# Scan outputs built in PSUM, wider exponentials in attention, and the last scan chunks evicted by VectorE

**Profile.** How to read it: one execution, slowest core, us unless ns; L and a number is a source line. 1 busy time by engine, 2 the same in 40 slices (tenths; PEclk the granted TensorE clock), 3 DMA queues, 4 the chain that set the end, 5 groups by cost and what they waited for, 6 DMA issues and landing times.

```text
span 891.3 us, 17259 instructions; the slowest of 8 cores (886.9 to 891.3 us)
## 1 busy us (share of the span) xinstructions
PE 799.5 (90%) x5682; PEld 431.4 (48%) x5682; DVE 572.4 (64%) x896; ACT 578.0 (65%) x1047; POOL 241.3 (27%) x265
## 2 busy tenths in 40 slices
PE   2889999999876899999999999999987698999994
PEld 0334455445444565664444445543544455666442
DVE  1488677664788356544868576766478745554486
ACT  3782387745489999993441158765458998998433
POOL 0010000057698100006610000007768610000560
PEclk9899999999979799999999999999986889999998
DMA  7993202200000593008970220320000079100046
GB/s 195 296 211 42 37 1 42 36 25 1 1 1 2 115 242 120 3 2 156 235 160 1 37 36 1 42 36 23 1 1 1 2 161 253 63 2 1 1 169 210
DMA packets 46240, 66.05 MB, mean 74 GB/s; under 512 B 5286, under 2 KB 23258, under 8 KB 46138
## 3 DMA queue, kind: packets, MB, share of 16 engines
q1 hardware_dynamic: 27290, 47.71, 17.7%
q0 software_dynamic: 18000, 16.89, 14.0%
q10 hardware_dynamic: 864, 0.35, 0.2%
HBM read 64.74 MB, written 17.45 MB: 92 GB/s over the span
## 4 chain that ended last, share of the span: by engine, by line
PE 70%; DVE 8%; ACT 8%; issue 6%; POOL 3%; SPq 2%; DMA 2%; DVEq 0%; ACTq 0%; POOLq 0%
PE psa L397 24%; PE psa L760 12%; PE psa L695 9%; PE psa L715 5%; PE psa L649 4%; PE psa L509 4%; PE psa L678 2%; SPq L1486 2%; DMA xT_sb<-xT 2%; PE psa L421 1%; ACT xn_sb L887 1%; DVE xn_sb L1238 1%; PE psa L683 1%; POOL xT_sb L1398 1%; PE psa L492 1%
## 5 line engine op out<-in xcount | busy, mean ns | idle before, releaser
L397 PE MATMUL psa<-xn_sb,ring 128*128 128x512 bf16 (+1 forms) x1112 | 247.9, 379 | 2.0 <-ACT scr_sb L837 1.9
L397 PEld LDWEIGHTS psa<-xn_sb,ring 128*128 128x128 bf16 (+1 forms) x1112 | 107.6, 98 | 129.9 <-issue 9.2
L887 ACT ACTIVATE xn_sb<-psa 128x1024 bf16<-128x1024 f32 (+2 forms) x160 | 138.4, 894 | 8.2 <-PE psa L715 3.5
L1329 POOL DMA_DIRECT2D ring<-w_in x12 | 10.7, 894 | 395.5 <-PE psa L397 244.9
L1081 DVE SCALAR_TENSOR_TENSOR scr_sb<-scr_sb,vec_sb 128x1024 f32<-128x1024 f32 x72 | 92.1, 1284 | 26.3 <-ACT scr_sb L837 21.0
L791 ACT ACTIVATE xn_sb<-xT_sb 128x512 bf16<-128x512 f32 x96 | 58.5, 627 | 77.8 <-DVE xT_sb L1293 70.7
L887 ACT ACTIVATE ring<-psa 128x1024 bf16<-128x1024 f32 (+1 forms) x80 | 71.5, 894 | 3.9 <-PE psa L715 1.5
L695 PE MATMUL psa<-xn_sb,scr_sb 128*128 128x512 bf16 (+1 forms) x240 | 68.3, 366 | 3.6 <-DVE xn_sb L1238 1.1
L695 PE MATMUL psa<-xn_sb,ring 128*128 128x512 bf16 (+1 forms) x240 | 64.3, 346 | 4.4 <-DVE xn_sb L1238 1.8
L1038 DVE SCALAR_TENSOR_TENSOR xn_sb<-xT_sb,vec_sb,scr_sb 128x512 bf16<-128x512 f32 x64 | 48.7, 821 | 30.1 <-ACT scr_sb L800 29.9
L1293 DVE TENSOR_TENSOR xT_sb<-xT_sb,psa 128x512 f32<-128x512 f32 x64 | 43.1, 682 | 33.5 <-PE psa L760 33.5
(11 more groups left out here) (190 smaller groups left out, 1514.1 us busy)
## 6 DMA issues: line engine op xcount, KB each, us to landing
xT_sb<-xT SPq DMA_DIRECT2D x64, 256.0 KB, 12.1
x1T<-xT_sb SPq DMA_DIRECT2D x32, 256.0 KB, 8.4
xT_sb<-x1T SPq DMA_DIRECT2D x32, 256.0 KB, 14.2
outT<-xT_sb SPq DMA_DIRECT2D x32, 256.0 KB, 2.8
yT_sb<-w_in SPq DMA_DIRECT2D x8, 512.0 KB, 14.2
ring<-w_in POOLq DMA_DIRECT2D x4, 1024.0 KB, 17.4
ring<-w_in POOLq DMA_DIRECT2D x4, 768.0 KB, 8.6
ring<-w_out POOLq DMA_DIRECT2D x2, 1024.0 KB, 20.5
```

The source lines that it names most:

```text
L397: ins = pe.matmul(ps[psi][0:m, :], lhsT=W(s, kc, c0, m), rhs=XN(tb, kc), start=kc == 0, stop=kc == 7)
L887: act.activation(out=PT(p)[:, 0:w], in_=psa[:, scores_in(p):scores_in(p) + w], func=AF.Exp, scale=scale).then_inc(*p_act.did(l, p))
```

**Timings so far.**

| | us |
|---|---|
| median of 3 runs | 892.15 (890.76 to 893.15) |
| the profiled execution, its own time | 893.0 |
| its span on core 2, the slowest | 891.3 |
| spans of the 8 cores | 886.9 to 891.3 |
| mean granted clock of TensorE, over the cores | 0.957 to 0.969 |

**Computes.**

```python
SEQ, SSD_CHUNK, SSD_HEADS, SSD_HEAD_DIM, SSD_STATE = 2048, 128, 6, 64, 128     # 16 chunks

def ssd_chunked(xh, dt, a, bh, ch):
    ...
    scores = jnp.einsum('bclhn,bcshn->bhcls', cc, bc) * segsum_exp(a_cs)
    y_diag = jnp.einsum('bhcls,bcshp->bclhp', scores, xd)
    decay_states = jnp.exp(a_cs[..., -1:] - a_cs)
    states = jnp.einsum('bclhn,bhcl,bclhp->bchpn', bc, decay_states, xd)
    ...                                       # prev: the state before each chunk, by a scan over chunks
    y_off = jnp.einsum('bclhn,bchpn,bhcl->bclhp', cc, prev, jnp.exp(a_cs))
    return (y_diag + y_off).reshape(b, s, h, p)

# then y = y + xh * d_skip;  y = y * silu(s_z);  RMS norm over each of two groups of 192

def causal_block_attention(q_nope, q_rope, k_nope, k_rope, v):
        ...
        pr = jax.nn.softmax(jnp.where(mask, sc, -jnp.inf), axis=-1).astype(v.dtype)
        return jnp.einsum('bhqk,bkhd->bqhd', pr, v)
```

**Modification.** In the scan the off product goes to bank 5 or 6 by turns, VectorE scales it in place there, and TensorE adds the diagonal product to the same bank; VectorE then adds the bank to the skip term in SBUF (y2), so the GpSimd addition is gone. MT of the next chunk is built ahead of the eviction and of y2. Chunks 12 to 15 are evicted by VectorE too. In attention the steps hold up to three key tiles, 1536 columns in three banks (two such buffers, banks 0 to 5), and the whole diagonal is one step of 1280; the product with the values has one bank, 7. Buffers of queries and exponentials have new places, and the sides new steps.

```diff
         def szs(qb):
-            return xn[:, qb * 4096:qb * 4096 + 3072].bitcast(F32).rearrange("p (t e) -> p t e", e=384)
+            return xn[:, sz_at(qb):sz_at(qb) + 3072].bitcast(F32).rearrange("p (t e) -> p t e", e=384)
         def PT(p):
-            if p % 3 == 2:
-                return MC2["PT2"]
-            o = (2 + p % 3) * 4096 + 3072
-            return xn[:, o:o + 1024]
+            return ring[0][:, 2048:3584] if p % 3 == 2 else xn[:, 3072 + p % 3 * 8192:4608 + p % 3 * 8192]
...
         def turn_bank(c):
-            return 3 if c < 14 else (6, 5)[c - 14]
-
-        by_vector = (1, 3, 5, 7, 9, 11)
+            return 3 if c < 14 else (6, 7)[c - 14]
+
+        by_vector = (1, 3, 5, 7, 9, 11, 12, 13, 14, 15)
...
             qb = blocks[bi][1]
-            full = [(bi, [(kt, 0, 0), (kt + 1, 0, 512)], 1024) for kt in range(0, 4 * qb, 2)]
+            full = []
+            for k, n in ((), ((0, 2), (2, 2)), ((0, 3), (3, 3), (6, 2)), ((0, 3), (3, 3), (6, 3), (9, 3)))[qb]:
+                full.append((bi, [(k + j, 0, 512 * j) for j in range(n)], 512 * n))
             k = 4 * qb
-            return full + [(bi, [(k, 0, 0), (k + 1, 128, 512)], 896), (bi, [(k + 2, 256, 0), (k + 3, 384, 256)], 384)]
+            return full + [(bi, [(k, 0, 0), (k + 1, 128, 512), (k + 2, 256, 1024), (k + 3, 384, 896)], 1280)]
         P = [x for bi in range(len(blocks)) for x in steps_of(bi)]
         place = [i for bi in range(len(blocks)) for i in range(len(steps_of(bi)))]
         last_of = {x[0]: p for p, x in enumerate(P)}
-        small = [p for p, x in enumerate(P) if x[2] == 384]
-        wide = [p for p, x in enumerate(P) if x[2] > 384]
-        issued_at = {p: wide[max(k - 2, 0)] for k, p in enumerate(wide) if k >= 1}
-        issued_at[0] = issued_at[1] = -1
-        for j, p in enumerate(small):
-            if j >= 1:
-                issued_at[p] = max(issued_at[p - 1], small[j - 1])
         def scores_in(p):
-            return 7 * 512 if p in small else wide.index(p) % 2 * 1024
+            return p % 2 * 1536
...
                     ins.then_inc(*ssd_mm.did(l, c, "S"))
                     if c >= 1:
-                        on.wait_ge(*y_dve.at(l, c - 1, "y1" if c >= 2 else "Sb"))
-                        if c == 1:
-                            on.wait_ge(*cz_act.at(l, 14))
+                        on.wait_ge(*y_dve.at(l, c - 1, "Sb"))
+                        on.wait_ge(*(y_dve.at(l, c - 2, "y2") if c >= 2 else cz_act.at(l, 14)))
                         for g in range(2):
-                            ins = pe.matmul(ps[5][:, g * 192:(g + 1) * 192], lhsT=CT(g, c * 128),
-                                            rhs=Sb[:, g * 192:(g + 1) * 192], start=True, stop=True)
+                            ins = pe.matmul(ps[6 - i][:, g * 192:(g + 1) * 192], lhsT=CT(g, c * 128),
+                                            rhs=Sb[:, g * 192:(g + 1) * 192], start=g == 0, stop=False, skip_group_check=True)
                         ins.then_inc(*ssd_mm.did(l, c, "off"))
                     if c + 1 < 16:
                         group_scores(l, c + 1)
                     on.wait_ge(*mt_ok.at(l, c))
-                    on.wait_ge(*(prep_ok.at(l, *preps[5]) if c == 0 else y_dve.at(l, c - 1, "y2")))
+                    on.wait_ge(*(prep_ok.at(l, *preps[5]) if c == 0 else y_dve.at(l, c, "y1")))
                     for h in range(6):
-                        ins = pe.matmul(ps[6][:, h * 64:(h + 1) * 64], lhsT=MY["MT%d" % i][:, h * 128:(h + 1) * 128],
-                                        rhs=XD(c)[:, h * 64:(h + 1) * 64], start=True, stop=True)
+                        ins = pe.matmul(ps[6 - i][:, h * 64:(h + 1) * 64], lhsT=MY["MT%d" % i][:, h * 128:(h + 1) * 128],
+                                        rhs=XD(c)[:, h * 64:(h + 1) * 64], start=c == 0 and h == 0, stop=True, skip_group_check=True)
                     ins.then_inc(*ssd_mm.did(l, c, "diag"))
                 def values(kt):
-                    on.wait_ge(*(v_act.at(l, kt - 1) if kt > 10 else cz_act.at(l, 15)))
-                    pe.matmul(ps[2][:, 0:384], lhsT=kvn[:, kt * 128:(kt + 1) * 128], rhs=wkv[:, :], start=True,
+                    on.wait_ge(*(mt_ok.at(l, 15) if kt == 15 else v_act.at(l, kt - 1) if kt > 10 else cz_act.at(l, 15)))
+                    pe.matmul(ps[4 if kt == 15 else 2][:, 0:384], lhsT=kvn[:, kt * 128:(kt + 1) * 128], rhs=wkv[:, :], start=True,
                               stop=True).then_inc(*v_mm.did(l, kt))
...
                     for kt in values_at(c):
                         values(kt)
+                values(15)
                 on.wait_ge(*dl_ok.at(l, 15))
+                on.wait_ge(*v_act.at(l, 14))
                 scores_qk(l, 0)
-                on.wait_ge(*y_dve.at(l, 15, "S"))
-                scores_qk(l, 1)
-                values(15)
                 turn1(l, 13)
                 turn1(l, 14)
+                on.wait_ge(*yv_ok.at(l, 13))
+                on.wait_ge(*v_act.at(l, 15))
+                scores_qk(l, 1)
+                turn1(l, 15)
...
                     bi, parts, w = P[p]
                     h, qb = blocks[bi]
-                    if place[p] == 0 and bi >= 2:
-                        on.wait_ge(*yc_ok.at(l, bi - 2, "n"))
+                    if place[p] == 0 and bi >= 1:
+                        on.wait_ge(*yc_ok.at(l, bi - 1, "n"))
                     if p == 0:
                         on.wait_ge(*v_one.at(l))
-                    if p == 2:
-                        on.wait_ge(*yb_ok.at(l, 15))
-                    for kt, q0, c0 in parts:
+                        on.wait_ge(*yv_ok.at(l, 15))
+                    for kt, q0, c0 in sorted(parts):
                         for t in range(q0 // 128, 4):
                             c = c0 + t * 128 - q0
-                            ins = pe.matmul(ps[4 + bi % 2][:, t * 66:t * 66 + 65], lhsT=PT(p)[:, c:c + 128], rhs=VA(kt, h),
+                            ins = pe.matmul(ps[7][:, t * 66:t * 66 + 65], lhsT=PT(p)[:, c:c + 128], rhs=VA(kt, h),
                                             start=kt == 0 and t == 0, stop=kt == 4 * qb + t, skip_group_check=True)
                     ins.then_inc(*pv_mm.did(l, p))
                 for p in range(len(P)):
                     on.wait_ge(*p_act.at(l, p))
-                    if p == 0:
-                        pv(p)
-                        on.wait_ge(*yb_ok.at(l, 13))
-                        on.wait_ge(*v_act.at(l, 15))
-                    for n in range(p, len(P)):
-                        if issued_at[n] == p:
-                            scores_qk(l, n)
-                    if p >= 1:
-                        pv(p)
+                    if p + 2 < len(P):
+                        scores_qk(l, p + 2)
+                    pv(p)
                     for x in side_at(P[p][0], place[p]):
                         if x[0] == "t":
                             turn(l, x[1])
                         else:
                             prep(l, x)
-                    if p == 0:
-                        turn1(l, 15)
...
                 w = P[p][2]
                 on.wait_ge(*qk_mm.at(l, p))
-                if p >= 3 and issued_at[p] < p - 2:
-                    on.wait_ge(*pv_mm.at(l, p - 3))
                 act.activation(out=PT(p)[:, 0:w], in_=psa[:, scores_in(p):scores_in(p) + w], func=AF.Exp,
...
             def attention(l):
-                probs(l, 2)
-                for j in range(3):
-                    out(l, 15, j)
-                for p in range(3, len(P)):
+                for p in range(2, len(P)):
                     probs(l, p)
...
                 for c in range(16):
-                    y = Y[c % 2]
+                    y = ps[6 - c % 2][:, 0:384]
                     on.wait_ge(*ssd_mm.at(l, c, "S"))
...
                             dve.tensor_tensor(out=Sb, in0=Sf, in1=ps[7][:, 0:384], op=ALU.add).then_inc(*y_dve.did(l, c, "Sb"))
                         dve.tensor_tensor(out=Sf, in0=Sf, in1=ps[7][:, 0:384], op=ALU.add).then_inc(*y_dve.did(l, c, "S"))
-                        if c >= 3:
-                            on.wait_ge(*g_ok.at(l, c - 2, "y"))
-                        dve.tensor_tensor(out=h6(y), in0=h6(ps[5][:, 0:384]), in1=b6(SM["ecs"], c),
-                                          op=ALU.mult).then_inc(*y_dve.did(l, c, "y1"))
+                        dve.tensor_tensor(out=h6(y), in0=h6(y), in1=b6(SM["ecs"], c), op=ALU.mult).then_inc(*y_dve.did(l, c, "y1"))
                     else:
                         dve.tensor_copy(out=Sf, in_=ps[7][:, 0:384]).then_inc(*y_dve.did(l, c, "S"))
-                    if c - 4 in by_vector:
-                        on.wait_ge(*y_turn.at(l, c - 4))
-                        dve.tensor_tensor(out=yT[:, 2 * S_LEN:5 * S_LEN].rearrange("p (j t) -> p j t", j=3)[:, :, (c - 4) * 128:(c - 3) * 128],
-                                          in0=ps[turn_bank(c - 4)][:, 0:384].rearrange("p (j t) -> p j t", j=3),
```

(67 more changed lines are left out.)

**Outcome.** Run time went up by 5.9%.

The changed kernel takes 946.4 us (median), the kernel before 892.15 us: a ratio of 1.0589 with a 95% interval of 1.057 to 1.0608, slower by 54 us. 886 us were forecast. The ratio compares fast runs alone; two of the five runs of the changed kernel, 963.3 and 1047.0 us, are of a slower state of the chip, and the median of the other three is 945.8 us. The profiled execution has a span of 943.9 us on its slowest core, 4, where the one before had 891.3 us on core 2.

A forecast was written before the change was run, and what follows sets the result against it. The prediction took ScalarE to bound attention, with TensorE nearly level. Gains of 5 (attention) and 4 (tail) less 6 (scan) made 3 us a layer, 6 in all: 886 us, with 8 in 10 between 873 and 898.

The forecast's parts named there:

- Attention is set by ScalarE, and 42 fewer exponentials in a layer are worth 5 us: In attention: ScalarE sets the time; exponentials fall from 20 to 13 a head, taken as 5 us less a layer.
- The gain by fewer exponentials, 3.5 to 6.7 us a layer: In attention: each exponential dropped saves its small gap, 0.08 to 0.16 us, making 3.5 to 6.7 us a layer.
- The tail: Between scan and attention: evictions move to VectorE and a GpSimd pass leaves the last chunk's path, 4 us less a layer.
- The scan: In the scan: TensorE's queue behind y1 delays the next Sb, its part doubling at half clock; 6 us a layer lost.
- Taking GpSimd's addition away gives nothing back in the scan: In the scan: one GpSimd pass fewer in each chunk gains nothing, since it was hidden.
- The prediction's slow side: Scan loop costs 0.8 us more every chunk at low clock, attention gives only 2: about 898 us; chance of slower 0.26.

**Why the prediction was wrong.**

**The main cause of the 54 us is two waits of TensorE that the change puts in.** In attention the product with the values has one PSUM bank, so TensorE waits at the head of each block until VectorE has read the block before. In the scan the diagonal product waits for the scaled off product (y1) with other matmuls queued behind it, and while TensorE waits there its clock falls. With the old scan put back the changed kernel takes 914.2 us, 32.2 less than the 946.4; with VectorE's reading of that bank taken from SBUF, so that nobody waits for it (the attention outputs are then left out), 921.2, which is 25.2 less; with both, 889.3, against 892.95 of the kernel before, measured beside it.

- *Attention is set by ScalarE, and 42 fewer exponentials in a layer are worth 5 us*: this is the step that failed. It priced the exponentials and put the handover of the context bank at nothing, though the diff shows it plainly: two banks by turns became one, and the wait went from the block two before to the block before. TensorE must now stand at the head of every block until VectorE has taken the reciprocal and scaled; at times VectorE evicts a side first. One case in the kernel after, VectorE (L1222 evicts a side, L1244 is the reciprocal, L1246 the scaling), TensorE (L689 makes scores, L708 is the product with the values) and ScalarE (L868, the exponentials):

```profile
346.92 0.69 DVE L1222 CAST scr_sb<-psa 64x512 bf16<-64x512 f32 x1 [0.63 <-PE psa L677]
347.65 0.18 DVE L1244 RECIPROCAL ring<-psa 128x4 f32<-128x4 f32 x1
348.29 0.42 DVE L1246 TENSOR_TENSOR scr_sb<-psa,ring 128x256 f32<-128x256 f32 x1 [0.46 <-DVE ring L1244]
```

```profile
346.65 0.59 PE L689 MATMUL psa<-xn_sb,scr_sb 128*128 128x512 bf16 x2
348.86 0.46 PE L708 MATMUL psa<-ring 128*128 128x65 bf16 x10 [1.61 <-DVE scr_sb L1246]
```

```profile
350.62 1.24 ACT L868 ACTIVATE ring<-psa 128x1280 bf16<-128x1280 f32 x1 [2.25 <-PE psa L692]
```

  Just ahead of the wait TensorE had made two score matmuls, about 0.43 us of work, and behind it stood the scores that ScalarE needed next: ScalarE then stood idle for 2.25 us. Attention grew by 13.2 and 10.9 us in the two layers instead of falling by 5. The kernel before with that one bank and nothing else of the change took 929.3 us, 36.4 more: the wait costs with narrow steps as well. The Trainium skill (Perfetto Trace Analysis, Matmuls) advises to rotate independent matmul groups through different banks, so that the emptying of one overlaps the matmuls of the next; the trace agrees, with 19.2 us of waits in 23 handovers of the first layer where the rotation was given up. Sharing the bank in halves was not tried. The Trainium skill (PSUM — Partial Sum Buffer, PSUM bank collisions raise a hardware error) says that TensorE writing a bank while VectorE reads other columns of it in the same partitions raises an error; no run here shows it.
- *The gain by fewer exponentials, 3.5 to 6.7 us a layer*: mostly gone even without the handover. In the changed kernel with the old scan and without that wait, attention took 107.2 us against 108.1 in the first layer and 107.1 against 109.4 in the second. The exponentials of the first layer did sum to 99.5 us instead of 106.1, but ScalarE now waited 11.1 us for scores where it had waited 5.4. The 1280-column exponentials, which hold the whole diagonal, have most of it, 7.3 us (5.1 and 2.2 in the rows below, 295 to 400 us). The prediction noted that TensorE is nearly level with ScalarE, and still took 5.

```profile
L869 ACT ACTIVATE xn_sb<-psa 128x1280 bf16<-128x1280 f32 x15 | 18.4, 1237 | 5.1 <-PE psa L695 5.1
L869 ACT ACTIVATE ring<-psa 128x1280 bf16<-128x1280 f32 x8 | 9.9, 1242 | 2.2 <-PE psa L695 2.2
```

- *The tail, 4 us less a layer, as four evictions by ScalarE stand before the first exponentials*: mis-sized, by a misread row. The eviction it priced starts at 293.18 us, after the first exponential (292.38); of the last four only one, at 289.27, lies before it. From the last Sf to the first exponential the time fell from 7.1 to 6.4 us. Tail and attention together give 1.3 us in the first layer once the waits are out (7.1 + 108.1 against 6.7 + 107.2) and 2.5 in the second.
- *The scan: the diagonal product waits for y1, and TensorE's queue behind it must end before the next Sb; 3.4 us an even chunk, 3.95 an odd one, 6 us a layer*: the mechanism and the lengths at full clock were right, with 3.50 and 3.92 us measured where four matmuls that nobody reads, put into each wait, held the clock up. The term that was mis-sized is the clock. At nearly full clock (0.97) such a core took 49.6 us for the scan of the first layer, where the kernel before took 46.8: 2.8 us more, so 6 was too much for the full clock and too little for the clock that was granted. In the changed kernel itself half clock covered most of the scan in both layers (0.50 from 245 to 265 us; 0.66 over 240 to 290 us, where the kernel before had 0.82), a chunk took 4.8 us there, and the scan lost 13.0 and 15.9 us, not 6. So the larger part of that loss is the clock. The matmuls that nobody reads took 18.4 us off the kernel; moving four decay matmuls of a later chunk from behind the wait to ahead of it took 25.6 off, by a shorter queue and a higher clock together.
- *Taking GpSimd's addition away gives nothing back in the scan*: nothing given back shows, as no run with the new scan had a scan as short as before; it was not tested by itself.

What sets the clock of a single stretch stays open: over 240 to 290 us the eight cores of one execution of the changed kernel had means from 0.60 to 0.73.

The prediction's slow side named the loop through TensorE at a low clock, and gave it 898 us. Its own terms come to more: 0.8 us on each of 14 to 16 chunks is 11 to 13 us a layer, less 4 for the tail and 2 for attention, so 903 to 906 us. It named no cost in attention, and the measured time lay 48 us beyond the 898.

**What to carry to other kernels.**

When a diff takes a PSUM buffer from two banks to one, price the handover before any gain: the time until the reader is done, with what its engine has queued ahead, times the number of handovers (here 0.83 us times 23 in a layer). When a matmul is made to wait for a result that comes later in the loop, everything behind it in TensorE's queue waits too; put in front of the wait whatever does not need it. And in a loop where TensorE already idles, look at the granted clock of the stretch, and work out the loop at both levels: a loop in which TensorE waits longer can lose its clock as well, as it did here.

**What the runs showed of the hardware.**

- Waits of TensorE of 1.5 to 1.6 us, one in each turn of the scan loop and none longer, went with a granted clock of 0.50 for 20 us on end (1.2 GHz, while attention in the same kernel ran at 1.00, 2.4 GHz). Four useless matmuls of 384 columns in each such wait of ten chunks raised the mean over 50 us from 0.66 to 0.85 (0.97 on another core), and 18.4 us came off the kernel. The Trainium skill (TensorE: Matmul & The Clock Gate, A second HAM failure mode: psum-queue depth-cycling) describes the clock going up and down when TensorE idles briefly between groups of matmuls; the trace agrees, with stretches of 0.50 and 1.00 in the same scan.
- An exponential of 1536 columns over three banks takes 1.45 us, one of 1280 1.24 and one of 1024 1.02: 0.83 ns a column, with no price for the third bank.
